# Block 1's output projection split into an early and a late pass

### What does this kernel compute?

```python
def token_mixers(h_lat, h_ctx, ...):
    ...
    o_na = neighbourhood_attention(...)
    o_dn, c_dn = gated_deltanet(...)
    ...
    o_df = o_df.reshape(B, S, GROUP_HEADS, HEAD_DIM)
    diff_out = lambda o: rmsnorm(o, df_g) * (1.0 - lam_init)
    o_ft = fourier_mix(ft_u, ft_w)
    mix_lat = concatenate([o_na, o_dn, diff_out(o_df), o_ft], axis=-1)    # 4 x 256 columns

def gated_deltanet(lat, ctx, conv_w, a_log, dt_bias, norm_g):
    ...
    def step(s, xs):                                   # the recurrence over chunks, both directions
        u_i, w_i, qk_i, qd_i, kd_i, gl_i = xs
        v_new = u_i - w_i @ s
        o_i = qd_i @ s + qk_i @ v_new
        s = s * gl_i + kd_i^T @ v_new
        return s, o_i
    finish = lambda o, gate: rmsnorm(o, norm_g) * silu(gate)

def first_block(...):
    ...
    x = x + m[2] * (mix_lat @ w_out)                   # the output projection
    h = modulate(rmsnorm(x, norm2_g), m[3], m[4])
    x = x + m[5] * expert_choice_ffn(h, w_router, w_gate, w_up, w_down)
```

### Which lines change?

The reduction over `k` of each chunk's projection is split. `EARLY` holds the six `k` of neighbourhood attention (0, 1), Fourier (6, 7) and DiffAttention (4, 5); `LATE` holds DeltaNet's two (2, 3). Each pass of a chunk fills one PSUM bank with both token tiles, and VectorE gates it and adds it to `x` in two operations of 512 columns (before: 256 columns for each tile). Early chunk 0 stands in level 5 of the last inverse, chunks 1 and 2 between the recurrence's products, chunk 3 behind them; the late pass of all four follows DeltaNet's norm. DiffAttention's norm moves into levels 1 and 2 of the last inverse, with a GpSimd `rsqrt` of its own; transposes 0 and 2 move into levels 1 and 3. `mixT` gets other memory (that of `v_tm`), the load of the gate's row is issued earlier, DeltaNet's gain is multiplied into the gate while GpSimd works, and the norm of `h2` uses one operation for two. `acc` is replaced by `gain`, `gated_out` and `h2T_flat`.

```diff
--- before.py
+++ after.py
@@ -282,6 +282,9 @@
         begc_ready = sem("begc_ready")
         decay_masked = sem("decay_masked")
         head_squares = sem("head_squares")
+        df_squares = sem("df_squares")
+        df_rstd = sem("df_rstd")
+        df_ready = sem("df_ready")
         head_rstd = sem("head_rstd")
         chosen_ready = sem("chosen_ready")
         hbias_ready = sem("hbias_ready")
@@ -372,7 +375,8 @@
         conv_q = conv[:, 2048:2560].rearrange("p (c t) -> p c t", c=2)
         na_q = take(2 * S).rearrange("p (f t) -> p f t", f=2)
         df_q = take(2 * S).rearrange("p (f t) -> p f t", f=2)
-        v_tm = take(4 * 512).rearrange("p (t n) -> p t n", t=4)
+        v_flat = take(4 * 512)
+        v_tm = v_flat.rearrange("p (t n) -> p t n", t=4)
         gate_tm = take(2 * GW).rearrange("p (t n) -> p t n", t=2)
         ft_u = take(2 * GW).rearrange("p (t n) -> p t n", t=2)
         ab = take(64).rearrange("p (t n) -> p t n", t=4)
@@ -407,7 +411,7 @@
         kk_sb, dmat, emat, etm = c4[:, 0], c4[:, 1], c4[:, 2], c4[:, 3]
         ft_a = mpart
         scratch = cx[:, 1024:2048]
-        mixT = hT[:, 0:6 * S].rearrange("p (k t) -> p k t", k=6)
+        mixT = v_flat[:, 512:2048].rearrange("p (k t) -> p k t", k=6)
 
         xn = take(4 * D, "late").rearrange("p (t d) -> p t d", t=4)
         cursor["late"] -= 4 * D
@@ -429,8 +433,10 @@
         moe = take(KT * 2 * S)
         rows = take(4 * D).rearrange("p (i d) -> p i d", i=4)
         h2 = take(NT * D).rearrange("p (t d) -> p t d", t=NT)
-        h2T = take(KT * S).rearrange("p (k t) -> p k t", k=KT)
-        acc = take(NT * D).rearrange("p (t d) -> p t d", t=NT)
+        h2T_flat = take(KT * S)
+        h2T = h2T_flat.rearrange("p (k t) -> p k t", k=KT)
+        gain = take(D)
+        gated_out = take(512).rearrange("p (t n) -> p t n", t=NT)
         gate_y = take(512)
         w_rt = take(KT * E1).rearrange("p (k e) -> p k e", k=KT)
         rt = take(NT * E1).rearrange("p (t e) -> p t e", t=NT)
@@ -448,7 +454,9 @@
         RECUR = {(1, 5): [("so", 0, 0, 0)],
                  (2, 2): [("so", 0, 1, 1), ("ws", 1, 0, 1)], (2, 3): [("so", 1, 0, 1), ("ws", 1, 1, 0)], (2, 4): [("so", 1, 1, 0)],
                  (3, 1): [("ws", 2, 0, 2)], (3, 2): [("so", 2, 0, 2)],
-                 "end": [("ws", 2, 1, 3), ("ws", 3, 0, 3), ("so", 2, 1, 3), ("so", 3, 0, 3), ("ws", 3, 1, 2), ("so", 3, 1, 2)]}
+                 "end": [("wo", 1), ("ws", 2, 1, 3), ("ws", 3, 0, 3), ("wo", 2), ("so", 2, 1, 3), ("so", 3, 0, 3),
+                         ("ws", 3, 1, 2), ("so", 3, 1, 2), ("wo", 3)]}
+        EARLY, LATE = (0, 1, 6, 7, 4, 5), (2, 3)
         FIRST_VALUES = {(1, 4): (0, 0), (2, 1): (1, 1)}
         MODS_TURN = [9, 22]
         PAIRS = [(0, p) for p in range(4, 12)] + [(1, p) for p in range(12)]
@@ -1335,6 +1343,27 @@
                         last = mm(o[:, 256 + HD * h:256 + HD * h + HD], qk[:, d, t - 2, h, :], vnew[:, d, h, :], start=True, stop=True)
                 last.then_inc(banks.when_full(("so", step, d)), 1)
 
+            def mix_turn(i):
+                o = banks.new(("mixT", i))
+                pe.wait_ge(*banks.free(("mixT", i)))
+                for c in range(2):
+                    for t in range(NT):
+                        last = flip(o[:, S * c + P * t:S * c + P * t + P], mix[:, t, P * (2 * i + c):P * (2 * i + c) + P])
+                last.then_inc(banks.when_full(("mixT", i)), 1)
+
+            def project_mix(c, ks):
+                key = ("wo", c, ks)
+                pe.wait_ge(*arrived(("w_out", c)))
+                w = chunk(("w_out", c)).rearrange("p (k n) -> p k n", k=KT)
+                o = banks.new(key)
+                pe.wait_ge(*banks.free(key))
+                for t in range(NT):
+                    for k in ks:
+                        m = mixT[:, k, P * t:P * t + P] if k < 6 else ft_o[:, k - 6, P * t:P * t + P]
+                        last = mm(o[:, 256 * t:256 * t + 256], m, w[:, k, :], start=k == ks[0], stop=k == ks[-1])
+                last.then_inc(banks.when_full(key), 1)
+                last_user[("w_out", c)] = key
+
             key_products(0)
             decay_rows(0, 0)
             project(CHUNKS.index("dn_gate"), "dn_gate")
@@ -1375,6 +1404,19 @@
                                 lower_turn(t + 1, d)
                     for kind, step, d, u in RECUR.get((t, lv), ()):
                         (state_products if kind == "ws" else value_products)(step, d, u)
+                    if (t, lv) == (3, 1):
+                        for m in range(8):
+                            pe.wait_ge(*banks.read_out(("pv", m)))
+                        mix_turn(0)
+                    if (t, lv) == (3, 3):
+                        pe.wait_ge(df_ready, 1)
+                        mix_turn(2)
+                    if (t, lv) == (3, 5):
+                        for i in (0, 2):
+                            pe.wait_ge(*banks.read_out(("mixT", i)))
+                        for c in range(2):
+                            pe.wait_ge(*banks.read_out(("fto", c)))
+                        project_mix(0, EARLY)
                     for d in range(2):
                         if lv == 1:
                             pe.wait_ge(inverse_begun, 4 * t + d + 3)
@@ -1405,33 +1447,18 @@
                     for h in range(H):
                         last = mm(o[hpart(h), 256 + P * (h // 2):256 + P * (h // 2) + P], vk[d][:, 1, h, :], sv[d][:, 3, h, :], start=True, stop=True)
                     last.then_inc(banks.when_full(("uw", t, d)), 1)
-            for kind, step, d, u in RECUR["end"]:
-                (state_products if kind == "ws" else value_products)(step, d, u)
+            for kind, *at in RECUR["end"]:
+                if kind == "wo":
+                    project_mix(at[0], EARLY)
+                else:
+                    (state_products if kind == "ws" else value_products)(*at)
             assert n >= NA_N + 2 and n > len(PAIRS)
 
-            for i in range(3):
-                o = banks.new(("mixT", i))
-                pe.wait_ge(*banks.free(("mixT", i)))
-                pe.wait_ge(mix_ready, 3)
-                for c in range(2):
-                    for t in range(NT):
-                        last = flip(o[:, S * c + P * t:S * c + P * t + P], mix[:, t, P * (2 * i + c):P * (2 * i + c) + P])
-                last.then_inc(banks.when_full(("mixT", i)), 1)
-            for i in range(3):
-                pe.wait_ge(*banks.read_out(("mixT", i)))
-            for c in range(2):
-                pe.wait_ge(*banks.read_out(("fto", c)))
+            pe.wait_ge(mix_ready, 3)
+            mix_turn(1)
+            pe.wait_ge(*banks.read_out(("mixT", 1)))
             for c in range(4):
-                pe.wait_ge(*arrived(("w_out", c)))
-                w = chunk(("w_out", c)).rearrange("p (k n) -> p k n", k=KT)
-                for t in range(NT):
-                    o = banks.new(("wo", c, t))
-                    pe.wait_ge(*banks.free(("wo", c, t)))
-                    for k in range(KT):
-                        m = mixT[:, k, P * t:P * t + P] if k < 6 else ft_o[:, k - 6, P * t:P * t + P]
-                        last = mm(o[:, 0:256], m, w[:, k, :], start=k == 0, stop=k == KT - 1)
-                    last.then_inc(banks.when_full(("wo", c, t)), 1)
-                last_user[("w_out", c)] = ("wo", c, 1)
+                project_mix(c, LATE)
 
             for t in range(NT):
                 for g in range(2):
@@ -1718,6 +1745,9 @@
                 v = ROW_OF[i]
                 act.dma_start(dst[:, i, :], mod_rows[b:b + 1, D * v:D * v + D].to_broadcast([P, D])).then_inc(loaded_, 16)
 
+            def copy_mix(i):
+                copy_out(("mixT", i), mixT[:, 2 * i:2 * i + 2, :], lambda o: o.rearrange("p (c t) -> p c t", c=2))
+
             copy_lower(0)
             n = 0
             for t in range(4):
@@ -1728,13 +1758,16 @@
                     n += 1
                     if t < 3 and lv == 1:
                         copy_keys(t + 1)
+                    if (t, lv) == (3, 1):
+                        act.wait_ge(lower_ready, 8)
+                        act.wait_ge(mod_rows_stored[0], 16)
+                        load_row(0, rows, 0, gate1_loaded[0])
+                    if t == 3 and lv in (1, 3):
+                        copy_mix(lv - 1)
                     if t < 3 and lv == LAST:
                         copy_lower(t + 1)
                 for d in range(2):
                     copy_out(("uw", t, d), uw[:, d, t, :])
-            act.wait_ge(lower_ready, 8)
-            act.wait_ge(mod_rows_stored[0], 16)
-            load_row(0, rows, 0, gate1_loaded[0])
             act.wait_ge(mix_ready, 3)
             act.wait_ge(mod_rows_stored[1], 16)
             for i in (1, 2):
@@ -1742,10 +1775,9 @@
             for g in range(2):
                 act.dma_start(gate_y[64 * g:64 * g + 64, :],
```

(103 more changed lines are left out.)

### What does the profiler show before the change?

One profiled execution on the slowest core, in us unless ns is written; L12 is line 12 of the kernel. 1 busy time (PEld: TensorE's weight loads), 2 busy tenths in 40 slices (PEclk: granted clock), 3 DMA queues, 4 the chain that ended last, 5 costly groups with the idle time before them and its releaser, 6 DMA issues.

```text
span 2397.4 us, 28391 instructions
## 1 busy us (share of the span) xinstructions
PE 1964.6 (82%) x11110; PEld 1128.0 (47%) x11110; DVE 538.8 (22%) x1112; ACT 332.7 (14%) x604; POOL 110.0 (5%) x115
## 2 busy tenths in 40 slices
PE   4999999976767676767676676699999599999996
PEld 2677777864222222222222222388788444444442
DVE  2325466523000000000000000243341411111112
ACT  2022232001000000000000000221530111111111
POOL 0003221100000000000000000000100000000000
PEclk8999998976777776666666767799999699999999
DMA  7213443416999999999999999534334599999995
GB/s 315 71 53 141 176 163 120 177 41 280 423 422 422 422 422 422 422 422 422 422 422 422 422 422 422 222 126 144 124 123 170 219 407 421 422 422 422 422 421 233
DMA packets 102600, 729.03 MB, mean 304 GB/s; under 512 B 11424, under 2 KB 11904, under 8 KB 16000
## 3 DMA queue, kind: packets, MB, share of 16 engines
q1 hardware_dynamic: 98928, 714.94, 73.1%
q10 hardware_dynamic: 3600, 13.08, 1.5%
HBM read 726.88 MB, written 1.10 MB: 304 GB/s over the span
## 4 chain that ended last, share of the span: by engine, by line
PE 67%; DMA 21%; DVE 6%; issue 3%; ACT 2%; POOL 0%; DVEq 0%; ACTq 0%; SPq 0%; POOLq 0%
DMA ring<-in_w_down 18%; PE psum L701 8%; PE psum L488 8%; PE psum L835 7%; PE psum L476 5%; PE psum L734 4%; PE psum L1133 3%; PE psum L515 3%; PE psum L711 2%; PE psum L682 2%; DMA ring<-in_moe_w 2%; PE psum L1065 2%; PE psum L1396 2%; PE psum L1050 2%; PE psum L1124 2%
## 5 line engine op out<-in xcount | busy, mean ns | idle before, releaser
L488 PE MATMUL psum<-ring,main 128*32 128x512 f32 x2048 | 279.7, 695 | 87.5 <-ACT main L562 35.0
L507 PE MATMUL psum<-ring,main 128*32 128x512 f32 x1024 | 172.9, 794 | 83.8 <-DMA ring<-in_w_down 71.3
L701 PE MATMUL psum<-ring,main 128*64 128x512 f32 x1024 | 226.5, 594 | 2.2 <-DMA ring<-in_moe_w 1.2
L488 PEld LDWEIGHTS psum<-ring,main 128*32 128x32 f32 x2048 | 64.6, 122 | 284.0 <-issue 181.1
L835 PE MATMUL psum<-main,ring 128*128 128x256 f32 x768 | 170.0, 381 | 0.0
L835 PEld LDWEIGHTS psum<-main,ring 128*128 128x128 f32 x768 | 146.5, 191 | 21.9 <-issue 0.5
L701 PEld LDWEIGHTS psum<-ring,main 128*64 128x64 f32 x1024 | 72.5, 137 | 151.2 <-issue 149.8
L476 PE MATMUL psum<-main 128*128 128x32 f32 x512 | 112.5, 402 | 33.8 <-DVE main L540 33.8
L476 PEld LDWEIGHTS psum<-main 128*128 128x128 f32 x512 | 110.4, 332 | 57.5 <-DVE main L540 57.5
L547 DVE TENSOR_TENSOR main<-main,psum 128x512 f32<-128x512 f32 x16 | 11.0, 688 | 529.8 <-ACT main L565 529.8
L507 PEld LDWEIGHTS psum<-ring,main 128*32 128x32 f32 x1024 | 30.5, 133 | 209.5 <-DMA ring<-in_w_down 144.4
(11 more groups left out here) (401 smaller groups left out, 2271.4 us busy)
## 6 DMA issues: line engine op xcount, KB each, us to landing
ring<-in_moe_w SPq DMA_DIRECT2D x192, 1024.0 KB, 17.0
ring<-in_w_gate SPq DMA_DIRECT2D x128, 1024.0 KB, 26.5
ring<-in_w_up SPq DMA_DIRECT2D x128, 1024.0 KB, 26.0
ring<-in_w_down SPq DMA_DIRECT2D x128, 1024.0 KB, 20.5
ring<-in_w_mod SPq DMA_DIRECT2D x48, 1024.0 KB, 6.9
ring<-in_w_in SPq DMA_DIRECT2D x36, 1024.0 KB, 4.8
ring<-in_w_out SPq DMA_DIRECT2D x8, 1024.0 KB, 5.6
ring<-in_w_rnn_out SPq DMA_DIRECT2D x8, 640.0 KB, 4.0
```

Of the source, the lines that this page charges most:

```text
L488: last = mm(psum[32 * j:32 * j + 32, b, :], xg1[:, k, :], slot(n % SLOTS)[:, 512 * j:512 * j + 512], start=k == 0, stop=k == KT - 1)
L507: last = mm(psum[q:q + 32, BANK_Y, :], hidT[:, P * (f % 4) + 32 * (f // 4):P * (f % 4) + 32 * (f // 4) + 32], w[:, r, 512 * g:512 * g + 51 ...
L701: last = nc.tensor.matmul(psum[CAP2 * u:CAP2 * u + CAP2, b, :], xg2[:, 4 * h + k, CAP2 * u:CAP2 * u + CAP2], w[u][:, k, :], start=h == 0 a ...
```

### How fast was the old version?

| | us |
|---|---|
| median of 3 runs | 2399.05 (2395.05 to 2401.86) |
| the profiled execution's own time | 2399.59 |
| its span in the trace | 2397.4 |
| TensorE busy | 1964.6 (82%) |
| VectorE busy | 538.8 (22%) |
| ScalarE busy | 332.7 (14%) |
| GpSimd busy | 110.0 (5%) |
| mean granted TensorE clock | 0.843 |

### What was expected?

TensorE sets the pace up to the last inverse, then a serial chain of norm, queue and projection; -22 -6.5 -1.5 +16 +3 -2 = -13 us, carried whole, gives 2386.5 us, 2378 to 2395 in 8 of 10 cases.

### Did it help?

New time over old: 0.9955, so close to no change.

| | before | after |
|---|---|---|
| median of 7 runs, us | 2397.42 (2394.98 to 2402.68) | 2386.55 (2382.56 to 2392.94) |
| the profiled execution's own time | 2399.59 | 2389.63 |
| its span in the trace | 2397.4 | 2387.5 |
| TensorE busy | 1964.6 | 1964.3 |
| VectorE busy | 538.8 | 541.2 |

The changed kernel takes 0.9955 of the time before, 95% interval 0.9941 to 0.9970: 10.9 us less, between 7.2 and 14.1. TensorE's work is the same 11110 instructions; only their places differ. This execution of the changed kernel was 3.1 us over the median of its runs.

The account below looks back on a forecast made before the run.

Parts of the forecast that it names:

- as forecast (16): Early chunks 0, 1 and 2, in the last inverse and recurrence where TensorE is full: some 16 us exposed.
- 2 us back or more: Recurrence, which ran at a clock of 0.50: dense projections between its products lift some of it, 2 us or more.
- 6.5 us were to go: The 16.5 us before the projection lose DiffAttention's sums, products, the gains and part of the power: about 6.5 saved.
- The fused step: The fused h2 step after the projection: 0.76 us saved per token tile, 1.5 in all.
- The late pass: Projection behind DeltaNet's norm: 128 instructions become 32, 9 us for 30.68 with a slow start, 22 saved.
- The step that was mis-sized: DiffAttention's norm on VectorE inside the last inverse: adds 0.5 us.
- the small additions: Two transposes ahead 2 us, VectorE's wider last add 0.5, its norm inside the inverse 0.5: 3 us added.
- The slower case: Clock 0.50 from the recurrence on: chunks 1, 2 cost 11 us each, chunk 3 outlasts norm by 5, late pass 14: about 2405.

### Why was the prediction right?

**The outcome.** Forecast were 2386.5 us and 13 us less; measured were 2386.55 us and 10.9 less (interval 7.2 to 14.1), and in the trace 13.7 less between the recurrence's first product inside the last inverse and the experts' first matmul. That the forecast time was met to 0.1 us is luck: it stood on three runs of the kernel before with a median of 2399.05, and the seven runs give 2397.42. The main cause is the split of the projection: with it alone undone the kernel took 2394.87 us, 0.9986 of before, against 0.9955 with it; the same stretch of the trace was 10.1 us longer. The other parts of the change give 3.4 us in that run.

**Why the split gains, although TensorE does the same work.** The pass that must follow DeltaNet's norm shrinks from 30.7 to 8.9 us. Three of the four early chunks stand on the chain with their full length, 5.2, 5.4 and 5.4 us, as forecast (16); that a TensorE that is busy throughout hides nothing was right. That trades 21.8 us for 16; the rest of the split's gain is time in which TensorE idled or ran at half its clock. The fourth chunk runs inside the norm, where TensorE is busy for 6.9 of 9.9 us with the split and for 1.1 of 10.5 without. And dense products between the recurrence's small ones hold the clock: the later part of the recurrence runs at a granted clock of 1.00 (2.4 GHz) instead of 0.50 (1.2 GHz).

**The clock in the recurrence.** Forecast were 2 us back or more. The forecast took the whole recurrence as slow; in the kernel before its first 4.75 us ran at 0.95 and the 11.2 behind them at 0.50. With chunks 1 and 2 taken out of the recurrence it took 15.0 us, the last 11.3 at 0.50; with them it took 15.6, of which 5.4 are chunk 2: 4.8 us back. The clock's two levels are as the Trainium skill has them (TensorE: Matmul & The Clock Gate, What's actually happening): 1.2 and 2.4 GHz, with no value between in its trace events; the rows here show 0.50 and 1.00, and values such as 0.81 only as means of a window that holds both. Where those two chunks stand hardly matters in the sum, though: behind the recurrence they cost its clock but are partly hidden by the norm, and the kernel took 2386.22 us. So the clock is part of how this order gains, and not something that the split needs.

**The norm and the h2 step.** From the recurrence's last state to the late pass's start 6.5 us were to go, and 6.8 went: 16.8 to 9.9. GpSimd's power fell from 2.91 us for 16 columns to 1.83 for 8. The fused step saved 1.4 of the 1.5 forecast.

**The late pass.** It was put at 9 us for a slow start and took 8.88, with a mean clock of 0.81. With chunks 1 to 3 together ahead of it, it ran at 1.00 throughout and took 7.19. TensorE was busy for 0.61 of the 3.60 us ahead of the slow one, and idle for under 1 us ahead of the fast one.

**The step that was mis-sized: VectorE inside the last inverse.** It was put at 0.5 us for DiffAttention's norm, as if it fitted into VectorE's free time. It cost about 3.5: the four products (1.8 us in all) hold back the masks of the next level and the transposes of their own output, TensorE waits 1.84 us, and behind that wait its clock was 0.50 for some 3.3 us. With the products on GpSimd both vanished, and the stretch from the recurrence's first product inside the last inverse to level 4 fell from 26.2 us to 22.6 (22.0 before the change). That GpSimd's two kinds of product take 0.69 and 0.81 us is read from start to start, which is also how the Trainium skill (Perfetto Trace Analysis, GPSIMD Engine Instruction) wants them timed; the trace's own durations, 0.61 and 0.73, leave out the issue between them. VectorE's add of chunk 0 ahead of level 6's masks cost another 1.3 us, which the sum did not have; it is gone in the run without early chunks, but no run took it away alone. The sum came out because two errors cancelled: 3 us for the small additions should have been nearly 6 (5.3 inside the last inverse beside chunk 0, for the transposes, the norm and the first add, and 0.5 for the last add), and 2 us back in the recurrence should have been 5.4, clock and the hidden copy of u and w together (0.6).

**The slower case.** The strongest way to slower (the clock at 0.50 throughout, chunks 1 and 2 at 11 us each, chunk 3 outlasting the norm by 5, a late pass of 14) was put at about 2405 us; with its own terms it adds up to about 2409. The clock did not stay down, and no run came near either.

**What stays open.** The trace's stretch gained 13.7 us and the medians 10.9. In the profiled execution of the change the part from the experts' first matmul to the end took 1813.8 us, against 1810.7 before and 1809.4 to 1810.2 in the three experiments, whose instructions there are the same; that execution was also 3.1 us over its kernel's median, so the 3 us look like its own. The two figures agree within the interval, and with one trace for each kernel it is not shown whether the experts' stage gives anything back.

### What carries over to other kernels?

When one late input holds back a whole reduction, split the reduction: only its part of the products must follow it, and the partial sums cost VectorE one more round of adds. Count an early part as free only where the engine idles (here one chunk of four, 5.4 us); most of the rest of the split's gain came from what that work does to the clock (4.8 us), and with two of the chunks behind the recurrence as much came from what the norm then hid and from a faster late pass. Before a helper's work is put between two steps of a tight loop, ask which engine must answer next: 1.8 us on a VectorE that was busy for some 4.3 of 5.6 us cost 3.5, and the same products on an idle GpSimd cost none.

### What did the runs show of the hardware?

- Busy in the records does not mean a full clock. In the recurrence of the kernel before, from 484.7 to 489.0 us, TensorE was busy 4.30 of 4.30 us at a clock of 0.50, after small products (64 rows, 64 columns) with 3.99 of 4.75 us busy. The same products between dense ones of 128x128 by 256 columns ran at 1.00. 16 of the recurrence's products with 128 rows and 64 columns took 3.61 us at 0.50 and 1.93 at 1.00. The window ahead of it and the 16 products in the kernel before, then the 16 products in the changed kernel:
```profile
479.95:484.70 4.75, 3.99 (x34) 3.60 (x36) 0.85 (x2) 0.59 (x1) 0.00 (x0) 0.95 0.30 110
...
485.30 3.61 PE psum L1335 x16
```
```profile
506.11 1.93 PE psum L1343 x16
```
- In the last inverse, where TensorE had been full, a single wait of 1.84 us was followed by some 3.3 us at a clock of 0.50; with the wait gone the same products ran at 1.00. A wait of 1.29 us in the same inverse, at 484.58, was not: the window behind it stayed at 1.00.
```profile
485.87:491.12 5.25, 5.25 (x49) 4.68 (x49) 1.87 (x3) 0.60 (x1) 0.00 (x0) 1.00 0.01 3
```
- GpSimd's power in the norm took 2.91 us for 16 columns, 1.83 for 8: with half of the columns gone 63% of the time stays. The same operation on 8 columns took 1.64 us inside the inverse, so the number of columns is not all that sets it.
```profile
450.61 1.64 POOL L2710 TENSOR_TENSOR main<-main 128x8 f32<-128x8 f32 x1
```
